# First mixer: convolution tiles run ahead of the heads, layer norm placed in the last head's turn

**Profiler page.** One profiled execution on the slowest core, in us unless ns is written; L12 is line 12 of the kernel. 1 busy time (PEld: TensorE's weight loads), 2 busy tenths in 40 slices (PEclk: granted clock), 3 DMA queues, 4 the chain that ended last, 5 costly groups with the idle time before them and its releaser, 6 DMA issues.

```text
span 2300.1 us, 27233 instructions
## 1 busy us (share of the span) xinstructions
PE 2223.6 (97%) x9700; PEld 1738.3 (76%) x9700; DVE 1126.9 (49%) x1971; ACT 642.6 (28%) x1111; POOL 1478.3 (64%) x710
## 2 busy tenths in 40 slices
PE   7899999999999999999999999999899989999997
PEld 4777776767888887788777888887678767888886
DVE  5788878785333204666534222114877845222101
ACT  2222323313222103444333111103455534111100
POOL 3757655475777787544368777887322348877785
PEclk9999999999999999999999999999899989999999
DMA  5322222652323332222122332332112212332232
GB/s 226 101 73 84 92 83 80 231 184 75 99 91 91 101 100 86 71 75 82 47 74 91 93 98 91 101 100 82 56 65 68 70 47 82 92 98 92 93 108 82
DMA packets 56369, 215.96 MB, mean 94 GB/s; under 512 B 6216, under 2 KB 6216, under 8 KB 53088
## 3 DMA queue, kind: packets, MB, share of 16 engines
q1 hardware_dynamic: 52992, 206.96, 27.5%
q10 hardware_dynamic: 3296, 7.91, 1.0%
HBM read 212.70 MB, written 2.15 MB: 93 GB/s over the span
## 4 chain that ended last, share of the span: by engine, by line
PE 69%; issue 13%; POOL 11%; DVE 5%; ACT 2%; POOLq 0%; DMA 0%; DVEq 0%; SPq 0%
PE ps L337 56%; POOL w_hi L872 5%; POOL w_lo L878 5%; PE ps L541 4%; PE ps L1023 1%; PE ps L1150 1%; PE ps L1120 1%; ACT u_hi L421 1%; DVE u_lo L469 1%; PE ps L1215 1%; DVE ps L486 1%; PE ps L1247 1%; PE ps L1138 1%; POOL acc L460 0%; DVE hb L2143 0%
## 5 line engine op out<-in xcount | busy, mean ns | idle before, releaser
L872 POOL TENSOR_TENSOR w_hi<-raw,ones 128x1024 fp32r<-128x1024 f32 x315 | 602.6, 1913 | 589.0 <-DMA raw<-in_wstream 588.5
L878 POOL TENSOR_TENSOR w_lo<-raw,w_hi 128x1024 fp32r<-128x1024 f32 x342 | 833.9, 2438 | 185.4 <-ACT w_hi L1619 160.6
L337 PE MATMUL ps<-u_hi,w_hi 128*128 128x512 f32 x1760 | 716.9, 407 | 8.2 <-POOL w_lo L878 4.8
L337 PE MATMUL ps<-u_lo,w_hi 128*128 128x512 f32 x1760 | 696.4, 396 | 0.0
L337 PE MATMUL ps<-u_hi,w_lo 128*128 128x512 f32 x1760 | 696.3, 396 | 0.0
L337 PEld LDWEIGHTS ps<-u_hi,w_hi 128*128 128x128 f32 x1760 | 332.1, 189 | 87.9 <-issue 8.1
L337 PEld LDWEIGHTS ps<-u_hi,w_lo 128*128 128x128 f32 x1760 | 330.7, 188 | 80.7
L337 PEld LDWEIGHTS ps<-u_lo,w_hi 128*128 128x128 f32 x1760 | 331.8, 189 | 75.5 <-issue 3.1
L337 PE MATMUL ps<-f_hi,w_hi 128*128 128x512 f32 x528 | 208.6, 395 | 0.0
L337 PE MATMUL ps<-f_lo,w_hi 128*128 128x512 f32 x528 | 208.6, 395 | 0.0
L337 PE MATMUL ps<-f_hi,w_lo 128*128 128x512 f32 x528 | 208.6, 395 | 0.0
(11 more groups left out here) (332 smaller groups left out, 2901.6 us busy)
## 6 DMA issues: line engine op xcount, KB each, us to landing
raw<-in_wstream SPq DMA_DIRECT2D x342, 512.0 KB, 3.5
ada_buf<-in_ada SPq DMA_DIRECT2D x16, 1024.0 KB, 6.5
ada_start<-in_ada SPq DMA_DIRECT2D x8, 1024.0 KB, 16.6
cbc<-decay_rows ACTq DMA_DIRECT2D x7, 512.0 KB, 3.6
x<-in_xT SPq DMA_DIRECT2D x1, 2048.0 KB, 8.2
bc<-gate_rows ACTq DMA_DIRECT2D x4, 512.0 KB, 5.0
out_T<-x ACTq DMA_DIRECT2D x8, 256.0 KB, 2.2
prm<-in_params SPq DMA_DIRECT2D x1, 357.5 KB, 2.9
```

The costliest lines, as they stand in the source:

```text
L337: last = nc.tensor.matmul(out, a, b, start=(start and k == 0 and i == 0), stop=(stop and k == nk - 1 and i == 2))
L872: g.tensor_tensor(w_hi[slot][:], raw[slot][:], ones[:, 0:1].to_broadcast([P, D]), ALU.mult).then_inc(chunk_hi, 1)
L878: g.tensor_tensor(w_lo[slot][:], raw[slot][:], w_hi[slot][:].bitcast(f32), ALU.subtract).then_inc(chunk_split, 1)
```

**Timings so far.**

| What | Value |
|---|---|
| Median of 3 runs | 2291.11 us (2289.64 to 2454.26) |
| Time of the profiled execution | 2301.94 us |
| Its span | 2300.1 us |
| PE busy | 2223.6 us, 97% |
| DVE busy | 1126.9 us, 49% |
| ACT busy | 642.6 us, 28% |
| POOL busy | 1478.3 us, 64% |
| Mean granted clock of PE | 0.983 |

**Computes.**

```python
u = rms_norm(x, mix_pre_g) * (1.0 + sc1) + sh1
proj = u @ w_in                      # 4 heads of 256, gates, and 8 tiles of 128 for a and for gt
qk_raw, v, o_pre, gates, glu = split(proj)
q, k = split(silu(causal_dwconv(qk_raw, qk_conv_w, qk_conv_b)))     # 4 taps
h = mlstm_chunkwise(q, k, v, i_pre, f_pre)                          # 4 heads
h = rms_norm(h, ml_norm_g) * sigmoid(o_pre)

a, gt = split(glu)
y = causal_dwconv(a * sigmoid(gt), cv_dw_w, cv_dw_b)                # 31 taps, 1024 channels
y = silu(layer_norm(y, cv_ln_g, cv_ln_b))                           # over all 1024 channels

mix = concatenate([h, y]) @ w_out
x = x + g1 * rms_norm(mix, mix_post_g)
```

**Change tried.** The 48 chunks of the mixer come in a new order, `MIX_ORDER`. The turns of heads 0 and 1 hold three convolution tiles each (14 chunks), that of head 2 two (12 chunks), and that of head 3 none (8 chunks). The running sum of the tiles moves from DVE to POOL (`sum_tile`, at the chunks of `SUM_AT`). The layer norm stands in head 3's turn. Its squares are summed on POOL, and PE takes one matmul over that sum in place of eight. The output projection begins with the convolution's half of its first three tiles and then takes the heads' half. The first three tiles' halves exchange places in the load order. The tap order of DVE and the order of ACT are written out anew to suit.

```diff
+def _mix_order():
+    tile = lambda t: [(t // 2, 2 * (t % 2)), (t // 2, 2 * (t % 2) + 1)]
+    of = lambda h, *parts: [(h, j) for j in parts]
+    order = []
+    for h in (0, 1):
+        order += tile(3 * h) + of(h, 4, 5, 6) + tile(3 * h + 1) + of(h, 7, 8, 9) + tile(3 * h + 2) + of(h, 10, 11)
+    order += tile(6) + of(2, 4, 5, 6, 7) + tile(7) + of(2, 8, 9, 10, 11)
+    return order + of(3, *range(4, 12))
+SUM_AT = (18, 20, 26, 31, 33, 39, 43)
...
-        return C_WOUT1 + ((GROUP * half + n) if n < GROUP else 2 * n + half)
+        return C_WOUT1 + ((GROUP * (1 - half) + n) if n < GROUP else 2 * n + half)
...
+        def sum_tile(t):
+            if t == 1:
+                pool.wait_ge(v_cv[0].sem, v_cv[0].at("w0", 0))
+            else:
+                pool.wait_ge(q_ln.sem, q_ln.at(f"ys{t - 1}"))
+            pool.wait_ge(v_cv[t % 2].sem, v_cv[t % 2].at("w0", t // 2))
+            q_ln.did(g.tensor_tensor(acc[:], y[:, 0, :] if t == 1 else acc[:], y[:, t, :], ALU.add), f"ys{t}")
+        tiles = dict(zip(SUM_AT, range(1, KT)))
+        while at <= C_MIX + SUM_AT[-1]:
+            if at - C_MIX in tiles:
+                sum_tile(tiles[at - C_MIX])
+            split(at, at % SLOTS, 16 * (at // SLOTS) + 16, at + 1)
+            at += 1
+        for n in range(1, KT):
+            pool.wait_ge(a_ln.sem, a_ln.at(f"sq{n}"))
+            if n > 1:
+                pool.wait_ge(q_ln.sem, q_ln.at(f"sq{n - 1}"))
+            q_ln.did(g.tensor_tensor(acc[:], sq[0][:] if n == 1 else acc[:], sq[n % 2][:], ALU.add), f"sq{n}")
...
+        def ln_mean_pe():
+            pe.wait_ge(q_ln.sem, q_ln.at(f"ys{KT - 1}"))
+            p_ln.did(nc.tensor.matmul(ps[4][:], mean_w[:], acc[:], start=True, stop=True), "mu")
+        def ln_squares_pe():
+            pe.wait_ge(q_ln.sem, q_ln.at(f"sq{KT - 1}"))
+            p_ln.did(nc.tensor.matmul(ps[5][:], mean_w[:], acc[:], start=True, stop=True), "ss")
...
+            elif h == H1 - 1 and (n, k) == (0, 6):
+                ln_mean_pe()
+            elif h == H1 - 1 and (n, k) == (2, 0):
+                ln_squares_pe()
...
         att_scores_pe(H1 - 1)
-        pe.wait_ge(v_cv[1].sem, v_cv[1].at("ys", H1 - 1))
-        p_ln.did(nc.tensor.matmul(ps[4][:], mean_w[:], acc[:], start=True, stop=True), "mu")
-        for n in range(KT):
-            pe.wait_ge(a_ln.sem, a_ln.at(f"sq{n}"))
-            p_ln.did(nc.tensor.matmul(ps[5][:], mean_w[:], sq[n % 2][:], start=(n == 0), stop=(n == KT - 1)), f"s{n}")
+        pe.wait_ge(a_so.sem, a_so.at("so1", H1 - 1))
+        wout_pe(0, 1, range(KT))
         att_weigh_pe(H1 - 1, "den", 3, None)
         att_weigh_pe(H1 - 1, "num0", 6, 0)
         att_weigh_pe(H1 - 1, "num1", 7, 1)
-        pe.wait_ge(a_so.sem, a_so.at("so1", H1 - 1))
-        wout_pe(0, 0, range(KT - 2))
+        wout_pe(1, 1, range(KT))
         att_squares_pe(H1 - 1)
-        wout_pe(1, 0, range(KT - 2))
-        wout_pe(2, 0, range(KT - 2))
+        wout_pe(2, 1, range(KT))
+        for n in range(GROUP):
+            wout_pe(n, 0, range(KT - 2))
         for n in range(GROUP):
             wout_pe(n, 0, range(KT - 2, KT))
-        for n in range(GROUP):
-            wout_pe(n, 1, range(KT))
...
+        conv(7, 29, 0)
+        att_scores_dve(2)
         dve.wait_ge(p_ln.sem, p_ln.at("mu"))
         for n in range(KT):
             v_ln.did(V.tensor_tensor(y[:, n, :], y[:, n, :], ps[4][:], ALU.subtract), f"yc{n}")
-        att_scores_dve(H1 - 1)
+        qk_taps(3, 0)
+        att_divisor_dve(2)
+        qk_taps(3, 1)
+        diagonal_dve(3)
+        dve.wait_ge(a_ln.sem, a_ln.at("rstd"))
+        for n in range(KT):
+            v_ln.did(V.tensor_tensor(y[:, n, :], y[:, n, :], ps[5][:], ALU.mult), f"t{n}")
```

More of the change, by code:

```diff
@@ L68 @@
 HP_CVW, HP_CVB, HP_QKW, HP_QKB, HP_G = 0, 62, 64, 80, 84
+def _mix_order():
[6 more added lines that the diff above has]
+    return order + of(3, *range(4, 12))
+MIX_ORDER = _mix_order()
+SUM_AT = (18, 20, 26, 31, 33, 39, 43)
 class Steps:
@@ L604, in ada_dve_pieces @@
             if turn == 0 and s == 0:
-                dve.wait_ge(v_ln.sem, v_ln.at(f"lo{KT - 1}"))
+                dve.wait_ge(v_ln.sem, v_ln.at(f"hl{KT - 1}"))
             if turn:
@@ L693, in ada_pe @@
         p_ada.did(last, "sums")
-    v_gate = Steps(ctx, nc, "gate_dve", ["one", "ysum0", "zi", "zf", "lf", "b", "m", "A", "D", "dcol"])
+    v_gate = Steps(ctx, nc, "gate_dve", ["one", "zi", "zf", "lf", "b", "m", "A", "D", "dcol"])
     a_gate = Steps(ctx, nc, "gate_act", ["abs", "exp", "ln", "E"])
     p_gate = Steps(ctx, nc, "gate_pe", ["dT"])
-    v_cv = [Steps(ctx, nc, f"conv{i}_dve", ["gt"] + [f"w{j}" for j in range(CV_TAPS - 2, -1, -1)] + ["ys"]) for i in range(2)]
+    v_cv = [Steps(ctx, nc, f"conv{i}_dve", ["gt"] + [f"w{j}" for j in range(CV_TAPS - 2, -1, -1)]) for i in range(2)]
     v_qk = Steps(ctx, nc, "qk_dve", [f"c{n}_{t}" for n in range(4) for t in range(QK_TAPS - 2, -1, -1)])
@@ L714, in build, with mix_seq @@
     p_att = Steps(ctx, nc, "att_pe", ["vt0", "vt1", "qk0", "qk1", "qk2", "qk3", "den", "num0", "num1", "hs"])
-    MIX_ROT = (0, 2, 4, 5, 6, 7, 8, 9, 10, 11)
+    MIX_ROT = [(h, j) for h, j in MIX_ORDER if j not in (1, 3)]
     def mix_bank(h, j):
-        return {1: 4, 3: 5}[j] if j in (1, 3) else (len(MIX_ROT) * h + MIX_ROT.index(j)) % 3
+        return {1: 4, 3: 5}[j] if j in (1, 3) else MIX_ROT.index((h, j)) % 3
+    def mix_seq(h, j):
+        return C_MIX + MIX_ORDER.index((h, j))
     def head_col(h, o):
         return prm_col("head", HEAD_COLS * h + o)
[L726 to L730, removed]
+    p_ln = Steps(ctx, nc, "ln_pe", ["mu", "ss"])
+    a_ln = Steps(ctx, nc, "ln_act", [f"sq{n}" for n in range(KT)] + ["ln", "rstd"]
+                 + [x_ for n in range(KT) for x_ in (f"silu{n}", f"hi{n}")] + [f"hh{n}" for n in range(KT)])
+    v_ln = Steps(ctx, nc, "ln_dve", [f"yc{n}" for n in range(KT)] + [f"t{n}" for n in range(KT)]
+                 + [f"lo{n}" for n in range(KT)] + [f"hl{n}" for n in range(KT)])
+    q_ln = Steps(ctx, nc, "ln_pool", [f"ys{n}" for n in range(1, KT)] + [f"sq{n}" for n in range(1, KT)])
     def wout_seq(n, half):
-        return C_WOUT1 + ((GROUP * half + n) if n < GROUP else 2 * n + half)
+        return C_WOUT1 + ((GROUP * (1 - half) + n) if n < GROUP else 2 * n + half)
     a_ff1 = Steps(ctx, nc, "ff1_act", ["g", "a", "silu", "hi"], credit=2)
@@ L813, in load_chunk @@
             sp_.dma_start(raw[slot][:], src).then_inc(raw_landed[slot], 16)
[L815 to L822, removed]
+        load_chunk(C_GATE1, 0, wait=False)
+        for h, j in MIX_ORDER:
+            c = mix_seq(h, j)
+            load_chunk(c, c % SLOTS, wait=c >= SLOTS, at_=C_MIX + 12 * h + j)
         order = sorted((wout_seq(n, half), C_WOUT1 + 2 * n + half) for n in range(KT) for half in range(2))
@@ L941, in mix_gemm @@
             else:
-                r = len(MIX_ROT) * h + MIX_ROT.index(j) - 3
+                r = MIX_ROT.index((h, j)) - 3
                 if r >= 0:
-                    h_, j_ = r // len(MIX_ROT), MIX_ROT[r % len(MIX_ROT)]
+                    h_, j_ = MIX_ROT[r]
                     S, step = {0: (a_sg, "sg0"), 2: (a_sg, "sg1"), 4: (v_qk, "c0_0"), 5: (v_qk, "c1_0"), 6: (v_qk, "c2_0"),
@@ L947, in mix_gemm @@
                     pe.wait_ge(S.sem, S.at(step, h_))
-            c = C_MIX + 12 * h + j
+            c = mix_seq(h, j)
             gemm_chunk(pe, c, c % SLOTS, ps[mix_bank(h, j)][:], u_tiles, u_lows, 0, KT, True, True, hook=hook)
@@ L990, in att_squares_pe, with mix_hook @@
             p_att.did(last, "hs")
-        def mix_hook(h, j, k):
+        def ln_mean_pe():
[4 more added lines that the diff above has]
+            p_ln.did(nc.tensor.matmul(ps[5][:], mean_w[:], acc[:], start=True, stop=True), "ss")
+        def mix_hook(h, n, j, k):
             if (j, k) == (11, 3):
@@ L998, in mix_hook, with mix_turn_pe @@
                     gate_columns_pe()
-            elif (j, k) == (0, 2):
+            elif (n, k) == (0, 2):
                 att_scores_pe(h - 1)
-            elif (j, k) == (1, 4):
+            elif (n, k) == (1, 4):
                 att_weigh_pe(h - 1, "den", 3, None)
-            elif (j, k) == (2, 2):
+            elif (n, k) == (2, 2):
                 att_weigh_pe(h - 1, "num0", 6, 0)
                 att_weigh_pe(h - 1, "num1", 7, 1)
-            elif (j, k) == (3, 4):
+            elif (n, k) == (3, 4 if h < H1 - 1 else 2):
                 att_squares_pe(h - 1)
-        for h in range(H1):
-            for j in range(2 if h == 0 else 0, 12):
-                mix_gemm(h, j, lambda k, h=h, j=j: mix_hook(h, j, k))
+            elif h == H1 - 1 and (n, k) == (0, 6):
+                ln_mean_pe()
+            elif h == H1 - 1 and (n, k) == (2, 0):
+                ln_squares_pe()
+        def mix_turn_pe(h, turn, begun=0):
+            for n, (h_, j) in enumerate(turn):
+                if n >= begun:
+                    mix_gemm(h_, j, lambda k, n=n, h_=h_, j=j: mix_hook(h, n, j, k))
```

(178 more changed lines are left out.)

**Outcome.** Change in run time: +0.66%.

The changed kernel takes 2309.81 us in the median of 6 runs (2307.34 to 2315.3), the kernel before 2292.28 us. The ratio is 1.0066, with a 95% interval of 1.0051 to 1.0081, so the change makes the kernel slower by 0.7%, or about 15 us (12 to 19). The medians themselves lie 17.5 us apart; the ratio is formed from the fast runs alone, and one run of the kernel before, at 2454.26 us, is not among them. The profiled execution took 2307.34 us, with a span of 2304.7 us.

What follows compares the result with a forecast made beforehand. PE was taken to bound 230 to 345 us, with DVE busy 81%. The terms 9.1 + 3.1 + 3 + 1 - 3 = 13 us took 2291 to 2278 us, with 2267 to 2293 holding it 8 times in 10.

Steps and rivals of the forecast that it cites:

- I put 3 us of new PE waits on this: Turns of heads 0 to 3: DVE's in-order waits no longer all hide, costing PE 3 us, most at the mean.
- share of DVE: Mixer turns: DVE's busy share rises from 81% over four turns to more than 90% over the first three.
- Removed matmuls, 9.1 us: Between last head's turn and output projection: one matmul over the squares stays of eight, so about 9.1 us leave PE.
- I count the 3.1 us of waits and, as an estimate, 3 us of low clock: Before the squares' matmuls and the mean, 3.1 us of PE waits go; 3 us of low clock go too.
- 1 us of waits on POOL: Later PE waits on POOL, 2.5 us, may go or stay; 1 us counted as gain.
- The squares' sum should fit under the next product: Layer norm: seven chained adds on POOL fit under PE's next product; no size of its own given.
- The way to the other side: Three-tile turns: DVE falls behind, PE waits some 30 us, clock drops, time 2308 us; no chance of its own given.

**Why the prediction was wrong.**

The prediction was 2278 us, 13 us faster, and no more than 2293; the kernel became 15 us slower, at 2309.81.

**The main cause.** Steps of the attention stand in DVE's and ACT's queues behind work that is not urgent, PE waits for them, and its clock falls after the waits. DVE reached the score steps of heads 0 and 1 behind 21 taps of a convolution tile, and PE stood for 2.2 and 5.3 us. ACT took the squares of head 2's attention behind the next head's decays, a table load and two tiles of the new layer norm, and PE stood for 4.0 us. With the score steps moved forward alone the ratio to the kernel before fell from 1.0066 to 1.0031, and with the squares moved forward as well to 1.0001 (0.9987 to 1.0015). The whole loss is gone, though not one operation was removed. In the traces each of these engines took its steps in the order in which they were issued: the score step started at 257.33 us, as its 21 taps ended, and the ACT step of 1.08 us started 9 us after its input was there. The Trainium skill, in "Perfetto Trace Analysis" (Tensor Engine Instruction), calls ACT, DVE and GPSIMD strict FIFO. The trace agrees.

**"I put 3 us of new PE waits on this": this step failed.** It was the whole price of the new order, and it came out at 28.4 us. Up to the last output gate of the last head's turn PE's idle time grew from 3.4 to 19.3 us and its paid low clock (the part that doesn't fall in idle time) from nothing to 10.2 us; 2.3 us are the norm's own matmuls, which now stand there. The term was wrong in three ways. It left out ACT and POOL: the waits that hang on DVE were 2.2 and 5.3 us at the scores and 2.5 us at the mean, 10 us, and those at ACT and POOL 4.0 us at the squares of head 2 and 2.9 us at the sum of squares. It left out the clock: behind the waits at the scores and the mean alone 1.7 + 2.0 + 1.7 = 5.4 us went to low clock. And it was counted as a share of DVE. DVE was busy for 205.8 of the 240 us from 80 to 320 us, or 86% (83% before the change), not over 90%, and stood idle up to 4.7 us in the very turn in which PE had waited 5.3 us for it. What mattered was where the step stood in its queue. A shortage of DVE does play a part: with the score steps early PE waited 4.2 us at the mean, and with 7 of 30 taps cut from every tile not at all.

**Removed matmuls, 9.1 us: right in the main.** From 80 us to the norm of the mixer's output PE's work fell from 408.3 to 401.3 us, or 7.0 us: 9.4 us less behind the last head's turn and 2.3 us more in the turns.

**"I count the 3.1 us of waits and, as an estimate, 3 us of low clock", and 1 us of waits on POOL: right at the old place, not in the balance.** After the last head's turn all of it went, 6.1 us of idle time and 3.0 us of low clock, PE's 2.5 us for weight splits among it, and with the matmuls the gain there was 18.5 us, a little more than forecast. But the norm has waits at its new place as well, 2.5 us at the mean and 2.9 us at the sum of squares, 5.4 in place of 3.1, each with a drop of the clock that cost 1.7 us. These were not held against the gain.

**"The squares' sum should fit under the next product": it did not.** The chain of seven adds on POOL ran from 344.35 us, behind a weight split, to 354.8 us, 10.5 us, and PE stood 2.9 us for its result. One add takes 1.3 us, and as each waits for a square of ACT and ACT for the add before, the steps follow each other every 1.4 us. With 7 of 30 taps cut from DVE's work PE still waited 3.5 us there, so it isn't DVE's load. Taking PE's steps of the norm later, on top of the moved scores and squares, removed the wait at the sum and raised that for the q and k taps from 3.2 to 8.2 us.

**The way to the other side** was told with 2308 us, close to what was measured, and it lay outside the range that was to hold 8 times in 10. It had DVE falling behind and low clock following. That the number is close is partly luck: its 30 us were PE's waits for the last tile's sum and for banks (2278 + 30 = 2308), with nothing in the number for the clock, where idle time grew by 15.9 us and low clock by 10.2, and most of the waits were at the attention's steps.

**What stays open.** With the score steps and the squares moved forward the kernel is as fast as before, not faster. From 80 us to the norm of the mixer's output 7.4 us less work stand against 2.2 us more idle time and 3.3 us more paid low clock; the largest waits are the mean's 4.1 us and the sum's 2.9 us. Whether another order on DVE, ACT and POOL frees these too was not tried. One place to look is the first q product of the last head: DVE stood idle for 6.6 us before its taps, waiting for an ACT step that stands behind all eight squares of the norm. Of the 15 us, 9.9 are there at the start of that norm in the two profiled executions. The remainder was not traced; behind that point, in code that is the same, the profiled execution of the kernel before holds 8.2 us more low clock than that of the changed kernel, so this pair shows less than the medians. With 7 of 30 taps cut from both kernels the changed one is still about 5 us slower, and where these lie is not shown either.

**What to carry to other kernels.**

When work moves into a stage where the bottleneck engine hardly idled (3.4 us in some 295 here), price its new place as carefully as the old one: list, for each step of the helper engines that the bottleneck waits on, what stands ahead of it in the queue. Average busy shares can't show this, since an engine at 86% can be late by 5 us for one step and idle a few us later. Put the short steps that gate the bottleneck first and let long, patient work such as convolution taps fill in behind, and count new waits of the size seen here, 2.2 to 5.3 us, as likely to cost low clock besides: in the changed kernel 19.3 us of idle time came with 10.2 us of paid low clock.

**What the hardware showed that was not expected.**

After short waits PE ran below full clock: 2.2 us of idle time from 155 to 160 us was followed by 0.66 from 160 to 165 us, and cost 1.7 us more. It isn't certain for a given wait. Before the change PE idled 2.46 us from 110 to 115 us, and the next 5 us ran at 1.00:

```profile
110.00:115.00 5.00, 2.54 (x11) 1.75 (x10) 4.89 (x6) 2.56 (x4) 3.66 (x2) 1.00 0.39 105
115.00:120.00 5.00, 4.68 (x21) 3.42 (x19) 4.79 (x8) 0.00 (x0) 4.30 (x2) 1.00 0.00 0
```

After the change the same wait, for the taps of a product in head 0's turn, was 2.3 us long and was followed by a clock of 0.69:

```profile
115.00:120.00 5.00, 2.71 (x11) 1.90 (x10) 4.59 (x7) 3.76 (x6) 4.00 (x2) 0.97 0.33 105
120.00:125.00 5.00, 5.00 (x17) 3.91 (x16) 4.79 (x7) 2.04 (x3) 4.29 (x2) 0.69 0.00 0
```

So 1.7 us of the changed kernel's low clock come from a wait that both kernels have. With the score steps early a wait of 3.1 us from 345 to 350 us was followed by 1.00.

The Trainium skill, in "TensorE: Matmul & The Clock Gate" (Part 1), describes a gate with two levels that goes by how busy PE has been, and says that the point of change varies with when the work falls. The traces fit that: nearly equal waits, of 2.5 and 2.3 us, cost differently.
